# A two-layer diffusion block on one core: norms in two token parts, within the last tile of one phase and the first two tiles of the next

## What was changed

Tokens are taken in two halves (384 of 768, 256 of 512). The last tile of a phase computes its first half to the end before its second; the first half's sum of squares and root fall into the tile. The gain of the post norm is multiplied into `f_t` tile by tile during the phase. The post norm then runs half by half, chunks 2 and 5 on GpSimd and the other six on VectorE, with the product and the root in PSUM for VectorE. The squares of the new `x`, its sums and the next norm follow by halves too, and the first two tiles of the next phase take their first half of the tokens before the second, starting with `h_hi`. The output is stored by halves. At the start the vectors `c` and the first modulation weights are loaded ahead of the first two weight tiles, GpSimd makes these tiles' `w_lo`, and VectorE takes one more sum.

```diff
@@ -62,12 +62,17 @@
 SH1, SC1, GT1, SH2, SC2, GT2 = (NC * i for i in range(6))
 N_ADA = 6 * NC
 ADA_FIRST = (SC1 + NC) // 2
-FIRST_SUMS = "DDPDDPDDPDDPDDPDDPDDDPDDDPDDPDDP"
+FIRST_SUMS = "DDPDDPDDPDDPDDPDDPDDDPDDDPDDPDDD"
 ON_VECTOR = tuple(n for n, engine in enumerate(FIRST_SUMS) if engine == "D")
 ON_POOL = tuple(n for n, engine in enumerate(FIRST_SUMS) if engine == "P")
+LOW_AFTER = (5, 6)
 G_PRE_MIX, G_POST_MIX, G_PRE_FFN, G_POST_FFN = range(4)
+X_POOL = (2, 5)
+X_VECTOR = tuple(c for c in range(NC) if c not in X_POOL)
...
+def token_parts(T):
+    return tuple((T // 2 * q, T // 2 * (q + 1), 512 * q) for q in range(2))
+def segments(lo, hi):
+    return tuple((max(lo, a), min(hi, b), v) for a, b, v in STREAMS if max(lo, a) < min(hi, b))
...
@@ -453,16 +489,16 @@
             def weight_tile(u):
                 sp.dma_start(raw[:, u], wstream[tile_source(u)]).then_inc(raw_ld[u], 16)
-            weight_tile(0)
             for v in range(2):
                 sp.dma_start(c_b[:, v], bass.AP(cvec.tensor, v * D, [[0, P], [1, D]])).then_inc(s_cin, 16)
-            weight_tile(1)
             for k in range(ADA_FIRST):
                 sp.dma_start(first_units(k), adaT[2 * k:2 * k + 2].rearrange("u p d -> p u d")).then_inc(ada_0_ld[k], 16)
                 if 2 <= k < 6:
                     quarter = xT.rearrange("(k c p) t -> k p c t", k=4, p=P)[k - 2]
                     sp.dma_start(x[:, 2 * k - 4:2 * k - 2], quarter).then_inc(x_ld[k - 2], 16)
-                if k == 2:
+                if k in (3, 4):
+                    weight_tile(k - 3)
+                if k == 4:
                     sp.dma_start(bada[:], badaT).then_inc(s_in, 16)
                     sp.dma_start(gcol[:], gT).then_inc(s_in, 16)
             weight_tile(2)
...
                 first = first_out + RING
             stream(first, N_TILES)
             outT = out.rearrange("(c p) t -> p c t", p=P)
-            for c in range(0, NC, 2):
-                sp.wait_ge(x_upd, 2 * DEPTH * NC - NC + c + 2)
-                sp.dma_start(outT[:, c:c + 2], x[:, c:c + 2, 0:LAT]).then_inc(s_out, 16)
-            sp.wait_ge(s_out, 16 * NC // 2)
+            for q, (lo, hi, _) in enumerate(token_parts(LAT)):
+                for c in range(0, NC, 2):
+                    for k in range(2):
+                        x_ready(sp, 2 * DEPTH - 1, q, c + k)
+                    sp.dma_start(outT[:, c:c + 2, lo:hi], x[:, c:c + 2, lo:hi]).then_inc(s_out, 16)
+            sp.wait_ge(s_out, 16 * NC)
         @block.gpsimd
...
@@ -546,18 +584,43 @@
                 for b in range(b0, min(b0 + n, N_OUT - 1)):
                     pool.wait_ge(bank_free[b % 2], g0 + b // 2 + 2)
+                    if b == N_OUT - 2:
+                        for lo, hi, _ in token_parts(T):
+                            f = f_t[:, b, lo:hi]
+                            link(pool.tensor_tensor(sq[:, 0, lo:hi], f, f, ALU.mult))
+                            pool.tensor_tensor(sq[:, 1, lo:hi], sq[:, 1, lo:hi], sq[:, 0, lo:hi], ALU.add)\
+                                .then_inc(sq_sum, 1)
+                        pool.sem_inc(f_sq, 1)
+                        continue
                     f = f_t[:, b, 0:T]
                     link(pool.tensor_tensor(sq[:, 1 if b == 0 else 0, 0:T], f, f, ALU.mult))
+                    pool.sem_inc(f_sq, 1)
                     if b:
                         link(pool.tensor_tensor(sq[:, 1, 0:T], sq[:, 1, 0:T], sq[:, 0, 0:T], ALU.add))
-                    if b == N_OUT - 2:
-                        pool.sem_inc(sq_sum, 1)
+            def post_norm(m, T):
+                for q, (lo, hi, _) in enumerate(token_parts(T)):
+                    pool.wait_ge(f_rstd_copy, 2 * m + q + 1)
+                    for c in X_POOL:
+                        pool.wait_ge(f_gg, gained(m, c))
+                        link(pool.tensor_tensor(f_t[:, c, lo:hi], f_t[:, c, lo:hi], rstd[:, lo:hi], ALU.mult))
+                        pool.tensor_tensor(x[:, c, lo:hi], x[:, c, lo:hi], f_t[:, c, lo:hi], ALU.add).then_inc(x_upd_p, 1)
+                    for n, c in enumerate(X_POOL if squared[m] else ()):
+                        pool.wait_ge(x_upd_p, len(X_POOL) * (2 * m + q) + n + 1)
+                        pool.tensor_tensor(tmp[:, n, lo:hi], x[:, c, lo:hi], x[:, c, lo:hi], ALU.mult).then_inc(xp_sq, 1)
             def folded_tables(dst, table, n):
...
+            def first_low(u):
+                pool.wait_ge(w_hi_done, u + 1)
+                pool.tensor_tensor(w_lo[:, u].rearrange("p c n -> p (c n)"), raw[:, u],
+                                   w_hi[:, u].rearrange("p c n -> p (c n)").bitcast(F32), ALU.subtract)\
+                    .then_inc(w_lo_done, 1)
             pool.wait_ge(s_cb, 2)
             for m, n in enumerate(ON_POOL):
...
@@ -608,12 +673,14 @@
                 pool.wait_ge(mix_done, MIXERS * l + 3)
                 tp, T = TP[l], width[l]
+                squares(tp["wout"], 0, N_OUT, T)
                 if l == 0:
-                    squares(tp["wout"], 0, N_OUT, T)
+                    pool.wait_ge(x_back, 32)
+                post_norm(2 * l, T)
+                if l == 0:
                     ada_loads(12, 28)
-                else:
-                    squares(tp["wout"], 0, N_OUT, T)
                 squares(tp["out", len(FFN_CHUNKS) - 1], 0, N_OUT, T)
+                post_norm(2 * l + 1, T)
         @block.scalar
...
+            def root_logarithm(lo, hi, at):
+                link(act.activation(lnms[:, lo:hi], ps[2][:, at:at + hi - lo], ACT.Ln, bias=eps_c[:, 0:1], scale=1.0 / D))
+            def half_norms(m, g0, T, copied):
+                parts = token_parts(T)
+                def square_f(q):
+                    lo, hi, at = parts[q]
+                    if copied:
+                        act.wait_ge((half_done, blk_done)[q], (m + 1, 2 * g0 + N_OUT)[q])
+                        src = ps[1][:, at:at + hi - lo]
+                    else:
+                        act.wait_ge((f_last, bank_free[1])[q], (m + 1, g0 + N_OUT // 2 + 1)[q])
+                        src = f_t[:, NC - 1, lo:hi]
+                    act.activation(lnms[:, lo:hi], src, ACT.Square).then_inc(fsq_ready, 1)
+                def root_f(q):
+                    lo, hi, at = parts[q]
+                    act.wait_ge(fsq_used, 2 * m + q + 1)
+                    root_logarithm(lo, hi, at)
+                    act.activation(ps[3][:, at:at + hi - lo], lnms[:, lo:hi], ACT.Exp, scale=-0.5).then_inc(f_rstd, 1)
+                    act.activation(rstd[:, lo:hi], lnms[:, lo:hi], ACT.Exp, scale=-0.5).then_inc(f_rstd_copy, 1)
+                    if copied:
+                        act.activation(f_t[:, NC - 1, lo:hi], ps[1][:, at:at + hi - lo], ACT.Copy)\
+                           .then_inc((f_last, bank_free[1])[q], 1)
+                def square_x(q, n):
+                    lo, hi, _ = parts[q]
+                    x_ready(act, m, q, X_VECTOR[n])
+                    if n >= 2:
+                        act.wait_ge(xsq_used, TERMS * (2 * m + q) + n - 1)
+                    act.activation(sq[:, n % 2, lo:hi], x[:, X_VECTOR[n], lo:hi], ACT.Square).then_inc(xsq_ready, 1)
+                def root_x(q):
+                    lo, hi, at = parts[q]
+                    act.wait_ge(xsq_used, TERMS * (2 * m + q + 1))
+                    root_logarithm(lo, hi, at)
+                    act.activation(rstd[:, lo:hi], lnms[:, lo:hi], ACT.Exp, scale=-0.5).then_inc(x_rstd, 1)
+                def high(q, c):
+                    lo, hi, _ = parts[q]
+                    nn[0] += 1
+                    act.wait_ge(scaled, nn[0])
+                    for a, b, v in segments(lo, hi):
+                        ins = act.activation(h_hi[:, c, a:b], tmp[:, c % 2, a:b], ACT.Identity, bias=col_sh[:, c, v:v + 1])
+                    ins.then_inc(hhi_ready, 1)
+                square_f(0)
+                root_f(0)
+                if not squared[m]:
+                    square_f(1)
+                    root_f(1)
+                    return
+                square_x(0, 0)
+                square_f(1)
+                square_x(0, 1)
+                root_f(1)
+                for n in range(2, len(X_VECTOR)):
+                    square_x(0, n)
+                for n in range(4):
+                    square_x(1, n)
+                root_x(0)
+                for n in range(4, len(X_VECTOR)):
+                    square_x(1, n)
+                for q in range(2):
+                    for c in range(NC):
+                        high(q, c)
+                        if q == 0 and c == 3:
+                            root_x(1)
...
+            def side_by_side(g0, rhs_hi, rhs_lo, kc, T, parts, order):
+                base = hh[0]
+                hh[0] += kc * parts
                 for u in range(2):
                     pe.wait_ge(w_lo_done, 2 * g0 + u + 1)
                     pe.wait_ge(bank_free[u], g0 + 1)
-                for n, k in enumerate(order):
-                    ready(n)
```

(242 more changed lines are left out.)

110 lines of the change are left out of this document (39 added, 71 removed).

## The program it belongs to

```python
for l in range(DEPTH):                      # DEPTH = 2
    sh1, sc1, gt1, sh2, sc2, gt2 = split(silu(c) @ w_ada[l] + b_ada[l], 6)      # the same of c_ctx for the context
    u = modulate(rms_norm(x, g_pre_mix[l]), sh1, sc1) @ w_in[l]
    ...
    mix = concatenate([merge(o_a), o_b, merge(o_c), o_d]) @ w_out[l]
    x = x + gt1 * rms_norm(mix, g_post_mix[l])
    ffn = swiglu(modulate(rms_norm(x, g_pre_ffn[l]), sh2, sc2), w_ffn_in[l], w_ffn_out[l])
    x = x + gt2 * rms_norm(ffn, g_post_ffn[l])
    ...                                     # the context likewise, in layer 0
```

## Baseline

| what | value |
|---|---|
| time of the profiled execution, and its span | 1777.57 us, 1775.8 us |
| busy: TensorE products, VectorE, ScalarE, GpSimd | 94%, 55%, 34%, 9% |
| share of the chain that ended last: TensorE, VectorE, ScalarE | 88%, 7%, 2% |
| TensorE waiting for squares of ScalarE | 40.7 us, 7 times |
| TensorE waiting for `h_lo` of VectorE | 26.9 us, 4 times |
| granted clock of TensorE, mean | 0.982 of full speed |
| 982 products of 384 columns in a row | 170.21 us, 173 ns each |
| 103 products of 512 columns in a row | 23.36 us, 227 ns each |
| start: VectorE's first sum, VectorE's two `w_lo`, TensorE's first weight product | from 12.73 us, 2.28 us each, at 51.26 us |

### Its profile

How to read it: one execution, slowest core, us unless ns; L and a number is a source line. 1 busy time by engine, 2 the same in 40 slices (tenths; PEclk the granted TensorE clock), 3 DMA queues, 4 the chain that set the end, 5 groups by cost and what they waited for, 6 DMA issues and landing times.

```text
span 1775.8 us, 24707 instructions
## 1 busy us (share of the span) xinstructions
PE 1673.5 (94%) x10460; PEld 1490.3 (84%) x10460; DVE 971.8 (55%) x1607; ACT 608.8 (34%) x821; POOL 168.3 (9%) x196
## 2 busy tenths in 40 slices
PE   3899998999799999999999979999999899999996
PEld 1899987779599999999999959897677588888885
DVE  6988747843665554556644364654862633233335
ACT  6343424732432222221122144443563433332231
POOL 5110001004000000000000310000103000000003
PEclk9899999999899999999999989999999899999998
DMA  8352244012134344344332202213502133333333
GB/s 325 134 184 61 87 95 107 28 72 78 41 109 140 108 134 137 111 131 140 119 122 93 83 24 75 72 49 68 126 1 86 45 95 96 100 101 96 95 97 104
DMA packets 81966, 176.22 MB, mean 99 GB/s; under 512 B 39280, under 2 KB 40336, under 8 KB 81856
## 3 DMA queue, kind: packets, MB, share of 16 engines
q1 hardware_dynamic: 68640, 125.93, 23.6%
q0 software_dynamic: 13216, 48.71, 8.3%
HBM read 172.52 MB, written 2.10 MB: 98 GB/s over the span
## 4 chain that ended last, share of the span: by engine, by line
PE 88%; DVE 7%; ACT 2%; DMA 1%; issue 1%; SPq 0%; DVEq 0%; ACTq 0%
PE psum L912 77%; PE psum L1075 2%; PE psum L1086 2%; PE psum L1109 2%; DVE psum L1714 1%; DVE f_t L1369 1%; PE psum L1140 1%; DVE x L1373 1%; DVE s_sb L1446 1%; PE psum L963 1%; PE psum L1205 1%; DMA ada_0a<-in_adaT 1%; PE psum L987 1%; PE psum L1005 1%; PE psum L1188 1%
## 5 line engine op out<-in xcount | busy, mean ns | idle before, releaser
L912 PE MATMUL psum<-h_hi,w_hi 128*128 128x384 f32 (+1 forms) x1872 | 557.2, 357 | 27.4 <-DVE h_lo L1354 26.9
L912 PE MATMUL psum<-h_lo,w_hi 128*128 128x384 f32 (+1 forms) x1872 | 545.4, 351 | 0.0
L912 PE MATMUL psum<-h_hi,w_lo 128*128 128x384 f32 (+1 forms) x1872 | 545.1, 350 | 0.0
L1263 DVE TENSOR_TENSOR w_lo<-raw,w_hi 128x1024 fp32r<-128x1024 f32 x194 | 239.0, 1234 | 522.9 <-ACT w_hi L632 521.6
L912 PEld LDWEIGHTS psum<-h_hi,w_hi 128*128 128x128 f32 x1872 | 340.4, 189 | 56.5 <-issue 34.4
L632 ACT ACTIVATE w_hi<-raw 128x1024 fp32r<-128x1024 f32 x194 | 205.4, 1060 | 484.5 <-DMA raw<-in_wstream 484.3
L912 PEld LDWEIGHTS psum<-h_lo,w_hi 128*128 128x128 f32 x1872 | 344.2, 189 | 20.4 <-issue 1.4
L912 PEld LDWEIGHTS psum<-h_hi,w_lo 128*128 128x128 f32 x1872 | 343.8, 189 | 19.8
L1276 DVE CUSTOM_DVE_ANT_0 psum<-ada_w,c_b 128x1024 f32<-128x1024 f32 x144 | 182.5, 1267 | 13.9 <-DMA ada_w<-in_adaT 5.1
L912 PE MATMUL psum<-hid_hi,w_hi 128*128 128x384 f32 (+1 forms) x528 | 157.8, 352 | 0.0
L912 PE MATMUL psum<-hid_lo,w_hi 128*128 128x384 f32 (+1 forms) x528 | 157.8, 352 | 0.0
(11 more groups left out here) (182 smaller groups left out, 1480.7 us busy)
## 6 DMA issues: line engine op xcount, KB each, us to landing
raw<-in_wstream SPq DMA_DIRECT2D x196, 512.0 KB, 3.6
ada_w<-in_adaT POOLq DMA_DIRECT2D x80, 512.0 KB, 4.4
ada_0a<-in_adaT SPq DMA_DIRECT2D x6, 1024.0 KB, 14.1
na_r<-in_rpb SPq DMA_DIRECT2D x64, 64.0 KB, 4.2
x<-in_xT SPq DMA_DIRECT2D x4, 768.0 KB, 15.2
x<-in_xT POOLq DMA_DIRECT2D x2, 1536.0 KB, 8.4
ada_0b<-in_adaT SPq DMA_DIRECT2D x2, 1024.0 KB, 18.4
out_xT<-x SPq DMA_DIRECT2D x4, 512.0 KB, 2.8
```

The lines of the kernel that those rows point to most:

```text
L912: mm = pe.matmul(ps[u][:, at:at + hi - lo], w[:, slot, k], r[:, k, lo:hi], start=first, stop=last)
L1263: dve.tensor_tensor(w_lo[:, k % RING].rearrange("p c n -> p (c n)"), raw[:, k % RING], w_hi[:, k % RING].rearrange("p c n -> p (c n)").bit ...
```

## Timing with the edit

New time over old: 0.9903, so faster.

The kernel after takes 1760.86 us (median of 4 runs, 1759.75 to 1761.74) against 1778.03 us of before on the same chip: a ratio of 0.9903, with an interval of 0.9886 to 0.992. It is faster by 17 us, where 38 us were forecast and 1754 us was the upper end of the range.

A forecast was written before the change was run, and what follows sets the result against it. TensorE was taken to bound the kernel nearly everywhere (94% busy), except at four closings and the start. Savings of 12 + 9.5 + 10 + 4 + 2.5 = 38 us gave 1740 us, range 1727 to 1754.

The forecast's parts named there:

- the pair: Next phase's first two tiles, in token halves: VectorE sets their pace, giving back 2 to 3 us at 768 tokens.
- The parts of the gap: First closing, 768 tokens: next products about 13 us behind the last tile, not 29.0; net about 12 us saved.
- layer 1's mixer: Closing in the 512-token layer: gap falls from 21.1 us to about 11, 10 us saved.
- End of layer 0: Closing at the layer's end: VectorE's half sums and the column setup come first, about 9.5 us saved.
- The tail: Last product to span end, 17.5 us: keeps twelve halves of about 0.75 us and the store, 4 us saved.
- The start: Kernel start: two 2.28 us subtractions leave VectorE, one 1.43 us sum comes, first unit lands earlier; 2.5 us saved.
- The rival: 180 products of 256 columns take 379 ns, not about 113: costs 48 us, time 1788 us; chance of slower 0.04.

The follow-up runs named there:

- that run: The kernel after with 16 unread products of 128 columns added on TensorE in the gap at layer 0's end: 1759.98 us, ratio 0.9901.

## Looking back

### Why the prediction was right in direction and wrong in size

**The forecast of a gain held.** At the three places where a phase follows, the gaps before the next product are 36.2 us shorter in all. The last tiles in front of them take back 7.1 us, and the first two tiles behind them (the pair), up to the first product of the third, 14.5 us; 0.5 us more come in layer 1 just behind, where the fourth tile took 5.4 us and not 6.0, and 1.9 us at the start. That makes the 17 us. The parts of the gap were sized well: VectorE does six of eight chunks in halves, and the first half's root is ready 1.3 us before the last tile ends (448.9 against 450.2 us, forecast 1.5 us). Behind layer 0's mixer the next products came 13.7 us after the tile, forecast 13, with 1.9 us of sums in the tile, forecast 1.9; in layer 1's mixer the gap fell from 21.3 to 10.5 us, forecast about 11 with the sums, which come on top as 2.2 us.

**The step that failed is the pair.** The prediction let the first two tiles, now computed by token halves, give back 2 to 3 us at 768 tokens and nothing at 512. From its first product to that of the third tile the pair gave back 5.7 us behind layer 0's mixer, 4.8 us at the end of layer 0 and 4.0 us in layer 1, 14.5 us instead of 5. This is the main cause of the shortfall: of the 21 us that are missing it makes 9 to 10. The mechanism was named rightly, VectorE sets the pace of the pair and TensorE stands in it; its size was wrong, and two waits were not in the sum. Three parts of it, at 768 tokens:

- VectorE's pieces are dearer than the sum allowed. Before, a chunk was four operations over 512 and 256 tokens, 2.24 us. In halves it is six, 1.18 us for the first half (forecast 1.06) and 1.44 us for the second, where the border between the two kinds of token cuts it at 128 (forecast 1.33): 2.62 us, which is 3.0 us more over eight chunks than before and 1.8 us more than forecast. With `h_lo` written for 64 tokens of a piece alone the stretch from the first product to the first copy of the pair's results fell from 23.1 to 19.9 us and the kernel took 1753.5 us. The Trainium skill, "VectorE: DVE Perf Modes", section "Rules for kernel authors", asks for few operations in a chain of VectorE; the trace agrees (2.24 us in four, 2.62 us in six).
- The second half's root stands behind the fourth chunk on ScalarE, which works in order, and waits there for a sum that TensorE does after its third chunk. The fifth `h_hi` waits with it, and VectorE for 1.2 us. With the root behind the seventh chunk the wait fell to 0.3 us, and the pairs were 1.3, 1.3 and 1.0 us shorter.
- Before, VectorE was done with the pair 3.8 us ahead of TensorE, and the third tile's `w_lo` and, at the two mixers, a load of ScalarE's function tables (1.28 us) were done in that time. Now both stand behind the last chunk. At the two mixers the third tile waits 1.5 and 1.8 us, and what it waits for last is ScalarE: after the last `h_hi` that makes a `w_hi`, loads the tables and only then copies out the first tile's result. At the end of layer 0, where no tables are loaded, it waits 0.6 us, for VectorE's `w_lo`. No run moved the table load; its part is read from the trace alone.

Against these stands some 1.8 us: before, the pair ran at a granted clock of 0.91 and took 18.4 us, where 96 products at 173 ns take 16.6; after, the clock was 1.00.

The control is the pair for all tokens at once with everything else of the change kept: behind layer 0's mixer its first product came 4.5 us later, and pair and third tile's wait were 6.3 us shorter. The kernel took 1756.6 us, about 3 us less than the change. The earlier start was worth less than its pieces.

**End of layer 0.** Forecast 9.5 us, measured 2.3: some 2 us of the difference are the pair's. The rest lies in front of it. The prediction had VectorE's half adds there, but not their place: the first stood behind the `w_lo` of a weight tile that was still on its way, and began 2.4 us after its product had ended. With the add first the tile and the gap were 3.2 us shorter (25.2 us from the end of the tile before, against 27.2 to 30.9 us in the traces that leave the place as it is), and the kernel took 1756.2 us. Some 2 us of the difference no run took apart. The granted clock was 0.73 on average in the gap, at 1.2 GHz for part of it behind 3.9 us in which TensorE had stood idle, and the sums there took 1.29 us each, against about 0.65 us at 2.4 GHz; with a clock of 0.98 the gap was 2.0 us shorter, though that run lost as much in its last tile.

**The tail.** From the last product to the end, forecast 4 us, measured none. VectorE was done with `x` 9.2 us after the last product and not 14.5 us, which is 5.3 us of gain. The last tile took 3.2 us more (sums of squares, and a wait for GpSimd's adds), and the end behind the last `x` 2.1 us more, since GpSimd now works to the last half and its closing drain ends the span. With GpSimd left out of the last half the stretch from the last `x` to the end fell from 5.3 to 2.6 us, and the kernel took 1757.5 us.

**The start** brought 1.9 us, forecast 2.5: VectorE ends its sums earlier, but one of GpSimd's (2.35 us) and its sum on ScalarE are now the last.

**The rival did not come.** The prediction named products of 256 columns at 0.379 us each as the way to a slower kernel. They ran at 0.12 us each, about half of the 0.227 us for 512.

### What to carry to other kernels

When a phase is cut to start the next one sooner, work out the pace behind the new start as well as the start itself: per piece, the busy time of each engine with its real operations, and which engine comes out last. Cut the sums and norms, whose halves hide in other work, before cutting the hand-over that feeds TensorE, and keep cuts off borders that make extra operations. In an engine that works in order, put an operation as late as its consumer allows, and look at what each engine still has to do at the very end.

### What had not been expected of the hardware

GpSimd's closing drain, at the end of the program, lasted 7.75 us before, 8.54 us after and 8.54 us with GpSimd's last half left out, until 7.8 us after its last operation each time. In the kernel after, the program ended 0.5 us behind it; in the other two the stores ended later than the drain. The drains of the other engines in these three traces took less: SyncE's 7 ns, VectorE's 17 ns, ScalarE's and TensorE's 0.7 to 1.2 us. What GpSimd's waits for, no run shows.
